# A two-layer trunk: latent-attention scores as three rounded products

**Profiler page.** How to read it: one execution, slowest core, us unless ns; L and a number is a source line. 1 busy time by engine, 2 the same in 40 slices (tenths; PEclk the granted TensorE clock), 3 DMA queues, 4 the chain that set the end, 5 groups by cost and what they waited for, 6 DMA issues and landing times.

```text
span 1970.7 us, 28769 instructions
## 1 busy us (share of the span) xinstructions
PE 1847.0 (94%) x11276; PEld 1660.0 (84%) x11276; DVE 1409.8 (72%) x2032; ACT 1022.0 (52%) x1397; POOL 333.0 (17%) x507
## 2 busy tenths in 40 slices
PE   5999799999999999998997899997999999999994
PEld 3997687899999999998996787895788888888883
DVE  5487786556665666546486886456988898888887
ACT  4245687533121211124235787445777777777772
POOL 0084541110000000001084531100000000000002
PEclk9999799999999999999998899997999999999997
DMA  9226200124444344421230000019999999999995
GB/s 343 65 96 220 86 1 23 44 65 139 161 140 165 134 160 141 144 80 49 72 102 28 1 1 1 2 38 355 386 406 385 417 403 398 396 396 400 376 396 219
DMA packets 112438, 366.21 MB, mean 186 GB/s; under 512 B 7456, under 2 KB 65216, under 8 KB 85936
## 3 DMA queue, kind: packets, MB, share of 16 engines
q1 hardware_dynamic: 94448, 303.50, 41.1%
q0 software_dynamic: 13536, 48.39, 7.0%
q10 hardware_dynamic: 4320, 12.49, 1.6%
HBM read 349.23 MB, written 15.12 MB: 185 GB/s over the span
## 4 chain that ended last, share of the span: by engine, by line
PE 80%; DVE 8%; ACT 6%; DMA 3%; issue 2%; POOL 0%; SPq 0%; DVEq 0%; POOLq 0%; ACTq 0%
PE PS L2506 28%; PE PS L2395 26%; PE PS L2044 8%; PE PS L2450 5%; PE PS L2487 5%; PE PS L2133 3%; ACT E L932 2%; PE PS L2157 2%; PE PS L2168 2%; ACT PT L905 1%; DVE KCn L1320 1%; DVE NM L1387 1%; DMA araw<-in_w_ada_head 1%; DMA raw<-in_w_ada_head 1%; DVE SS L1303 1%
## 5 line engine op out<-in xcount | busy, mean ns | idle before, releaser
L2506 PE MATMUL PS<-H,split 128*128 128x320 f32 x2304 | 339.8, 309 | 1.2 <-DVE H L1941 1.2
L2506 PEld LDWEIGHTS PS<-H,split 128*128 128x128 f32 x2304 | 338.1, 188 | 2.8 <-DVE H L1941 1.9
L1105 ACT CAST split<-raw 128x2048 fp32r<-128x2048 f32 (+2 forms) x62 | 109.0, 1759 | 218.3 <-PE PS L2506 177.4
L1588 DVE TENSOR_TENSOR msplit<-raw,msplit 128x2048 fp32r<-128x2048 f32 x82 | 187.9, 2292 | 37.6 <-ACT msplit L1062 37.6
L1677 DVE TENSOR_TENSOR split<-raw,split 128x2048 fp32r<-128x2048 f32 (+2 forms) x62 | 131.9, 2127 | 107.5 <-ACT split L1105 107.2
L2395 PE MATMUL PS<-split,HT 128*128 128x512 f32 x816 | 197.1, 398 | 2.8 <-DVE HT L1567 2.4
L1588 DVE TENSOR_TENSOR split<-raw,split 128x2048 fp32r<-128x2048 f32 x82 | 186.6, 2289 | 17.8 <-ACT split L1062 17.8
L1062 ACT CAST msplit<-raw 128x2048 fp32r<-128x2048 f32 x82 | 157.0, 1914 | 71.9 <-PE PS L2395 57.8
L2395 PE MATMUL PS<-msplit,HT 128*128 128x512 f32 x816 | 191.1, 390 | 0.4 <-DVE msplit L1588 0.4
L2395 PEld LDWEIGHTS PS<-split,HT 128*128 128x128 f32 x816 | 152.8, 191 | 34.6 <-DVE HT L1567 2.8
L2395 PEld LDWEIGHTS PS<-msplit,HT 128*128 128x128 f32 x816 | 153.0, 188 | 32.6 <-DVE msplit L1588 0.8
(11 more groups left out here) (351 smaller groups left out, 3106.0 us busy)
## 6 DMA issues: line engine op xcount, KB each, us to landing
raw<-in_moe_w_gate SPq DMA_DIRECT2D x55, 1024.0 KB, 7.4
raw<-in_moe_w_down SPq DMA_DIRECT2D x55, 1024.0 KB, 8.2
raw<-in_moe_w_up SPq DMA_DIRECT2D x54, 1024.0 KB, 7.5
DOTW<-in_w_ada_rows POOLq DMA_DIRECT2D x56, 512.0 KB, 3.9
raw<-in_w_ada_head SPq DMA_DIRECT2D x16, 1024.0 KB, 7.1
mraw<-in_moe_w_up SPq DMA_DIRECT2D x14, 1024.0 KB, 7.3
mraw<-in_moe_w_gate SPq DMA_DIRECT2D x13, 1024.0 KB, 7.8
mraw<-in_moe_w_down SPq DMA_DIRECT2D x13, 1024.0 KB, 8.1
```

The source lines that it names most:

```text
L1105: A.copy(split[u % 2][:, 0, 0:w], src[:, 0:w]).then_inc(S["split_hi"], 1)
L1588: V.tensor_tensor(msplit[n % M_SPLIT][:, 1, :], mraw[n % M_RAW], msplit[n % M_SPLIT][:, 0, :].bitcast(f32), ALU.subtract).then_inc(S["piec ...
L2506: ins = T.matmul(PS[:, 4 * (u % 2) + 2 * c + hf, 0:HALF], W[:, w, k, c * P:(c + 1) * P], A(a, k, hf), start=(k == 0 and w == 0 and a == 0) ...
```

**Timings so far.**

- median of 3 runs (lowest, highest): 1976.39 us (1970.28, 1976.72)
- the profiled execution, its own time: 1972.72 us
- its span: 1970.7 us
- TensorE matmul busy, share of the span: 1847.0 us, 94%
- VectorE busy: 1409.8 us, 72%
- ScalarE busy: 1022.0 us, 52%
- score matmuls of the second kind (two records for each of the 108 in f32): 216 records
- copies to LT on ScalarE: 36
- mean granted TensorE clock: 0.972

**Computes.**

```python
def softmax_attention(q, k, v):
    scale = QK_C ** -0.5
    def block(qb):
        s = jnp.einsum('bqhd,bkhd->bhqk', qb, k).astype(F32) * scale
        p = jax.nn.softmax(s, axis=-1)
        return jnp.einsum('bhqk,bkhe->bqhe', p.astype(v.dtype), v)
    return sweep_query_blocks(block, q)
...
    o_c = softmax_attention(q_c, kc_all, vc_all)
```

**Patch.** The tile of turned queries and keys becomes two tiles of type f32r. ScalarE's copy writes the upper part; a new VectorE operation, `turn_lo`, subtracts it from PSUM and writes the remainder. The next group of turns, which has the same bank, waits for the remainder too. Each score matmul in f32 becomes three in f32r: upper by upper, upper by remainder, remainder by upper.

```diff
-TURNS = 9 * HEADS
+TURNS, C_TURNS = 9 * HEADS, 3 * HEADS
...
-        LTS = [[at(f"LT{l}0", [QK, (NT + KT_TILES) * P], OFF_V[l] + 9216),
-                at(f"LT{l}1", [QK, (NT + KT_TILES) * P], OFF_SPLIT + 16384)] for l in range(DEPTH)]
+        LTS = [[[at(f"LT{l}00", [QK, (NT + KT_TILES) * P], OFF_V[l] + 9216, f32r),
+                 at(f"LT{l}01", [QK, (NT + KT_TILES) * P], OFF_Q[l] + 7680, f32r)],
+                [at(f"LT{l}1{w}", [QK, (NT + KT_TILES) * P], OFF_SPLIT + 16384 + 5632 * w, f32r) for w in range(2)]]
+               for l in range(DEPTH)]
...
-                    dst, first, end = LTS[l][s], 512 * g, 11 * P
+                    dst, first, end = LTS[l][s][0], 512 * g, 11 * P
...
+            def turn_lo(h, g):
+                dve.wait_ge(S["turn_out"], l * TURNS + groups_before(h) + g + 1)
+                hi, lo = LTS[l][h % 2]
+                cols = slice(512 * g, min(512 * (g + 1), 11 * P))
+                V.tensor_tensor(lo[:, cols], PS[0:QK, 1, 0:cols.stop - cols.start], hi[:, cols].bitcast(f32),
+                                ALU.subtract).then_inc(S["turn_lo"], 1)
...
+                hg = groups_at(k, 0)
                 if 0 <= k + 1 < ITEMS:
...
+                if hg is not None and hg[0] >= HEADS:
+                    turn_lo(*hg)
                 if outputs_at(k):
                     dve.wait_ge(S["o_ready"], l * outputs_ready(ITEMS) + outputs_ready(k))
...
                 if h or g:
                     pe.wait_ge(S["turn_out"], n)
+                if l or h > HEADS or (h == HEADS and g):
+                    pe.wait_ge(S["turn_lo"], l * C_TURNS + (3 * (h - HEADS) + g if h >= HEADS else 0))
...
                 if j % NT == 0 and c == 0:
-                    pe.wait_ge(S["turn_out"], l * TURNS + groups_before(h + 1))
+                    if h < HEADS:
+                        pe.wait_ge(S["turn_out"], l * TURNS + groups_before(h + 1))
+                    else:
+                        pe.wait_ge(S["turn_lo"], l * C_TURNS + 3 * (h + 1 - HEADS))
...
+                    out = PS[:, 2 + 2 * (n % 2) + hf, 0:width]
                     if h < HEADS:
...
-                    else:
-                        LT = LTS[l][s]
-                        q, k_ = LT[:, t * P:(t + 1) * P], LT[:, TOK + first:TOK + first + width]
-                    ins = T.matmul(PS[:, 2 + 2 * (n % 2) + hf, 0:width], q, k_, start=True, stop=True)
...
+                    for a, b in ((0, 0), (0, 1), (1, 0)):
+                        ins = T.matmul(out, LTS[l][s][a][:, t * P:(t + 1) * P],
+                                       LTS[l][s][b][:, TOK + first:TOK + first + width], start=(a == b == 0), stop=(a == 1))
...
-                            pe.wait_ge(S["turn_out"], (l + 1) * TURNS)
+                            pe.wait_ge(S["turn_lo"], (l + 1) * C_TURNS)
```

More of the change, by code:

```diff
@@ L404, in trunk_program @@
                  "ct_turned ct_hi ct_lo lat_ready lat_q lat_k subln_gained "
-                 "inverted quotients q_stacked k_stacked turned turn_out scored max_ready exp_ready w_ready pt_ready pt_out o_ready ot_out o_stored "
+                 "inverted quotients q_stacked k_stacked turned turn_out turn_lo scored max_ready exp_ready w_ready pt_ready pt_out o_ready ot_out o_stored "
                  "subln_sq subln_sum subln_done mix_turned mix_hi mix_lo conv_hi conv_lo act_hi act_lo "
@@ L2127, in score @@
                     first = P + hf * HALF if t else 0
+                    out = PS[:, 2 + 2 * (n % 2) + hf, 0:width]
                     if h < HEADS:
-                        q, k_ = QT[s][:, c, t * P:(t + 1) * P], KT[s][:, c, first:first + width]
-                    else:
-                        LT = LTS[l][s]
-                        q, k_ = LT[:, t * P:(t + 1) * P], LT[:, TOK + first:TOK + first + width]
-                    ins = T.matmul(PS[:, 2 + 2 * (n % 2) + hf, 0:width], q, k_, start=True, stop=True)
+                        ins = T.matmul(out, QT[s][:, c, t * P:(t + 1) * P], KT[s][:, c, first:first + width], start=True,
+                                       stop=True)
+                        continue
+                    for a, b in ((0, 0), (0, 1), (1, 0)):
+                        ins = T.matmul(out, LTS[l][s][a][:, t * P:(t + 1) * P],
+                                       LTS[l][s][b][:, TOK + first:TOK + first + width], start=(a == b == 0), stop=(a == 1))
                 ins.then_inc(S["scored"], 1)
```

**Predicted.** TensorE was taken to set the pace in the second kind's heads. A gain of 9.6 us less 5 us given back made some 4.5 us off 1976.4: 1972 us, range 1965 to 1980.

**Effect.** Run time stayed within half a per cent, up by 0.4%.

| | before | after |
|---|---|---|
| median of 20 runs (lowest, highest) | 1971.53 us (1966.94, 1982.91) | 1979.31 us (1975.87, 1984.77) |
| ratio to before, 95% interval | | 1.004 (1.0031 to 1.005) |
| the profiled execution, its own time | 1972.72 us | 1982.34 us |
| its span | 1970.7 us | 1980.3 us |
| mean granted TensorE clock | 0.972 | 0.972 |

The kernel became slower by about 8 us. First the engines' totals on the page after; the columns are busy time, its share of the span, and the instructions.

The account below looks back on a forecast made before the run.

Parts of the forecast that it names:

- its 4.5 us: Whole kernel: net saving forecast, 9.6 us gained on scores less 5 us given back, taken off 1976.4 us.
- The products: Scores of 640 keys in second-kind heads: six rounded matmuls of 320 columns take 0.88 us, against 1.08 before.
- The gain of 9.6 us: Second-kind heads' scores: 0.2 us less in each of 48 items, all on the chain; twelve context items count for nothing.
- The length of the remainder: VectorE's 36 added subtractions: one of 512 columns takes about 0.69 us, judged from 277 ns for 128 and 549 for 384.
- That gives back 0.5 us in each of the ten heads: Third group of turns waits for the second's remainder, so the values product starts near 322.55, not 322.04: 5 us in all.
- an item's time to spare: Turns of a head: the first and last groups have one item's slack, so no loss was counted for them.
- The strongest way to slower: VectorE waits for ScalarE's copy; thirty TensorE waits of 0.5 us or more, 1983 us; slower by over 0.3%: chance 0.15.

**Why the prediction was wrong.**

**Forecast and outcome.** The prediction was 1972 us, no change or slightly faster. Against a kernel before of 1971.53 us the changed one took 1979.31: slower by 0.4% (0.31 to 0.5%). The time lies inside the range of 1965 to 1980, the direction is wrong. That it lies inside is in part luck: the forecast took its 4.5 us off 1976.4, the median of three runs, and the median of twenty is 4.9 us lower.

**The main cause** is that TensorE waits, before the third and at times before the second of the three groups in which a latent-attention head's queries and keys are turned, until VectorE has taken the remainder of the group before, since all three use one PSUM bank. The trace after has 16.7 us of such waits in 16 places; the trace before can have none, as it has no remainder there. With the remainder and its waits alone, the scores left as one full product, the kernel took 0.82% (0.54 to 1.1%) more than before, some 16 us. With the same subtractions on VectorE and no wait on TensorE it took 0.18% less than before (0.35% less to none). With the whole change and the groups moved apart in time, waits of 2.2 us were left, and the time was that of the kernel before (0.9995, 0.9975 to 1.0015).

The Trainium skill, in PSUM — Partial Sum Buffer, PSUM bank collisions raise a hardware error, says that two engines may not use the same bank in the same partitions at once and that the hardware does not hold one back. No run here shows it, since every kernel orders the two. The wait could not be left out in any case: the next group overwrites what the remainder still has to read.

**The products: the price right, the gain a little large.** Six rounded matmuls were to take 0.88 us where four records of the full ones took 1.08, and the chain after has 0.88. The gain of 9.6 us, 0.2 in each of 48 items, that was worked out from it is a little large: the products alone, with no remainder, gained 0.36% (0.14 to 0.58%), 7 us. The step from the first values product of a head to that of the next fell by 0.6 us, from 11.54 to 10.95 in the mean, not by four times 0.2. In that kernel the chain of waits leaves TensorE for ScalarE for 2.6 us of the step that ends at 330.26 us, where before it left it for 1.3, so ScalarE took back a part. The Trainium skill, in FP8 and Floating Point Precision, TensorE Precision Notes, gives a true f32 product four passes through the array. The traces agree in direction, not in proportion: three passes for four would be 0.81 us, an estimate by that page and the 1.08 us of the trace, and 0.88 was measured.

**The length of the remainder: right.** 0.69 us was forecast for 512 columns, 686 ns is the median in the trace.

**The step that failed: "That gives back 0.5 us in each of the ten heads".** This term of the sum, 5 us for the third group's wait for the second group's remainder, was some 15 us: the kernel went from 0.36% below the one before, with the products alone, to 0.4% above it, with all the waits and the falls of the clock told below in it. The forecast took the copy and the remainder as starting at once, each as soon as the work before it was done, and it let only the third group wait. The eight steps from one head's values product to the next head's that the trace after shows (309.51, 322.84, 335.93, 348.73, 362.28 us in the first layer, 1191.34, 1203.96, 1216.01, 1228.81, 1242.30 in the second) last 13.0 us in the mean, where they last 10.95 with the products alone: 2.0 us a head, not 0.5. Some 0.6 of them are the falls of the clock. With the remainder alone, the scores left as one full product and the clock at 1.00, the same steps last 12.83 against 11.54 before, 1.3 more. Four of the 16 waits, 2.8 us, lie outside these ten heads, where the first latent-attention head of each layer is prepared; the forecast had no term for them. Three things make up the 2.0.

- The links do not follow at once. In the head at 333 us the second group was turned at 333.2; ScalarE's copy began 0.2 us later, behind an exponential, and VectorE's remainder 0.6 us after the copy's end, behind a maximum and an inversion. From the end of the second group to the third is 2.24 us, not the 1.37 of the forecast (0.58 copy, 0.69 remainder, 0.1 hand-overs). The inversion alone is not what counts: with the remainder ahead of it in VectorE's queue the kernel still took 0.34% (0.19 to 0.5%) more than before, and TensorE waited 15.7 us.
- VectorE's queue holds other chains. In one head of each layer the second group's remainder stands behind the steps of a root for the outputs of the other kind of head. The chain of waits after has, in the first layer (start, length, engine, output, line; L859 is ScalarE's copy of the turned group, L1355 the remainder, L1375 and L1377 steps of the root, L1345 the inversion, L2187 the values product):

```profile
343.26 0.59 ACT LT L859
...
343.95 0.69 DVE LT L1355
344.64 0.58 DVE OC L1383 x3
345.21 0.11 DVE NTO L1375
...
346.24 0.20 DVE RTO L1377
...
347.21 0.16 DVE RC L1345
...
347.39 0.70 DVE LT L1355
...
348.73 2.19 PE PS L2187 x20
```

  The first group's remainder is done at 344.64, the second's only at 348.09, and 3.45 us lie between. The forecast had the first group "an item's time to spare", so that the second would not wait; the second waits as well, though less. The groups by form between 298 and 385 us tell the two apart, as a head's second group begins with a block of queries, QC, and its third with one of keys, KCn (L2469 is the line of the turns; busy time, mean ns of one, and the last figure is the idle time before, and what ended it; the one wait before QC, at 319.29 us, is a second group's):

```profile
L2469 PE MATMUL PS<-ident,KCn 128*96 128x128 f32 x30 | 5.3, 289 | 6.3 <-DVE LT L1355 6.3
L2469 PE MATMUL PS<-ident,QC 128*96 128x128 f32 x25 | 4.4, 275 | 0.8 <-DVE LT L1355 0.8
```

- After some of these waits TensorE's clock fell. In the stretches of the kernel after (length, TensorE busy, granted clock, DMA share, GB/s):

```profile
318.00:320.00 2.00, 1.22 (x11) 1.00 0.01 4
320.00:322.00 2.00, 0.75 (x9) 0.89 0.00 0
322.00:324.00 2.00, 2.00 (x15) 0.50 0.00 0
324.00:326.00 2.00, 2.00 (x20) 0.76 0.00 0
```

  At 0.50, which is 1.2 GHz, a values product took 2.29 us and in the next fall 2.19, where it takes 1.24 at 1.00. The clock fell three times in the latent-attention heads, at 322, 349 and 1230 us; set against the same rows at full clock that is some 4.6 us. It is a second loss, not the main one: with the remainder alone the loss was there with the clock at 1.00 in both layers' stretches of these heads. Why it fell in one kernel and not in the other stays open.

**The strongest way to slower**, as the prediction named it, was VectorE standing waiting for ScalarE's copy while all three groups hold TensorE up by 0.5 us or more, 1983 us. It had the right engine and the right wait, and nearly the time. But VectorE's own standing costs little: with the same subtractions behind the same wait for the copy, and no wait on TensorE, the kernel took 1967.2 us, less than the 1972.0 of the kernel before beside it. And the waits are fewer and longer: 16 of 1.04 us in the mean, not thirty of 0.5.

**What to carry to other kernels.**

A buffer that one engine fills and others empty is free only when the last reader is done; where a second reader on a second engine needs what the first has copied, the first's copy, the second's turn in its engine's queue and its own length stand one behind the other in the time in which the buffer comes round. Where several groups go through one bank in successive items, add this up from where the engines' queues stand at that moment in the trace, not from the lengths of the instructions alone. With the groups given more room, the same work took no longer than the kernel before.

**What was not expected of the hardware.**

With 96 rows, three rounded products of 320 columns cost 0.44 us, half of 0.88, where a full f32 product takes 0.54, half of 1.08: a full one is worth 3.7 rounded ones. TensorE's clock fell to 0.50 for some 3 us after the 4 us from 318 to 322 us, in which the engine had been busy for 1.97; with the remainder alone, where TensorE waited about as often (15 waits, 15.4 us), it stayed at 1.00 through the latent-attention heads. With the whole change and the remainder ahead of the inversion (16 waits, 15.7 us) it fell in the second layer, to 0.83 in the mean from 1226 to 1236 us, and not in the first. In the kernel before, it stood at 1.00 in these heads.
